# Constant multiplications on TensorE in the work phases, the residuals and the first steps of each attention

### What does this kernel compute?

```python
def hybrid_layer(...):                    # block one, twice
    h = rms_norm(x) * (1 + scale) + shift # modulation from c
    p = h @ w_in                          # 3088 columns
    # three mixers side by side, each with its own gates:
    #   sliding_window_attention (8 heads, 2 key heads, sinks)
    #   retention (4 heads, chunks of 128, a state carried from chunk to chunk)
    #   gated_linear_attention (4 heads, chunks of 64, a decay per token)
    return x + gate * rms_norm(y @ w_out)

def second_block(...):                    # block two: layer 0 even, layer 1 odd
    for l in range(2):
        y, yc = mixer_even(...) if l == 0 else mixer_odd(...)   # two attentions each
        x = x + g1 * rms_norm_2(y)
        x = x + g2 * rms_norm_2(swiglu(h))
        # the context tokens likewise, in the even layer alone
```

### What does the change do?

A helper multiplies the identity with 256 columns of the constants, both float32, into a bank of PSUM; nothing reads the result. `Work` and `Residual` run it a given number of times on TensorE into bank 7, and `Attention` runs it after the scores of its first steps into bank 6. It waits for nothing, and nothing waits for it but what follows on TensorE and the barrier at the end of a phase.

```diff
+        def keep_clock(pe, n, bank=7):
+            for _ in range(n):
+                pe.matmul(ps[:, bank, 0:2 * P], ident, con[:, 0:2 * P], start=True, stop=True)
...
 class Residual, class Work:
             def tensor(self, pe):
-                pass
+                keep_clock(pe, self.clock)
...
 class Attention, tensor:
                     if loop < n:
                         self.score(pe, loop)
+                    if loop < len(self.clock):
+                        keep_clock(pe, self.clock[loop], self.SUM_BANK)
```

More of the change, by code:

```diff
@@ L717, in build, with __init__ @@
         class Residual:
-            def __init__(self, gates, last=False):
+            def __init__(self, gates, last=False, clock=0):
+                self.clock = clock
                 self.gates, self.T, self.last = gates, len(gates), last
@@ L770, in build, with __init__ @@
             TURN_BANK, SUM_BANK = 7, 6
-            def __init__(self, steps, probs, probs_t, stats, neg_sinks=None, sinks=None, neg_lambda=None, squares=None):
-                self.squares = squares
+            def __init__(self, steps, probs, probs_t, stats, neg_sinks=None, sinks=None, neg_lambda=None, squares=None, clock=()):
+                self.squares, self.clock = squares, clock
                 self.steps, self.probs, self.probs_t, self.st = steps, probs, probs_t, stats
@@ L1168, in build, with __init__ @@
         class Work:
-            def __init__(self, act=None, dve=None, pool=None, sp=None):
+            def __init__(self, act=None, dve=None, pool=None, sp=None, clock=0):
+                self.clock = clock
                 none = lambda eng: None
@@ L1631, in layer_one @@
                                       dst=P1[:, t, AQ + j * P:AQ + (j + 1) * P], other=P1[:, t, AG + j * P:AG + (j + 1) * P]))
-            schedule.append(Attention(steps, probs1, probs1_t, stats, neg_sinks, sinks))
+            schedule.append(Attention(steps, probs1, probs1_t, stats, neg_sinks, sinks, clock=(0, 0, 6)))
             def dve(eng):
@@ L1644, in pool @@
                                       c1t("rkdecay").unsqueeze(2).to_broadcast([P, 4, 64]), ALU.mult)
-            schedule.append(Work(dve=dve, pool=pool))
+            schedule.append(Work(dve=dve, pool=pool, clock=13))
             groups = []
@@ L1663, in dve @@
                     dve_s.chain(ins)
-            schedule.append(Work(dve=dve))
+            schedule.append(Work(dve=dve, clock=6))
             groups = []
@@ L1690, in dve @@
                     eng.tensor_scalar(g_qh[:, h], gqT[:, :], c1t("gheads")[:, h:h + 1], None, ALU.mult)
-            schedule.append(Work(act=act, dve=dve))
-            schedule.append(Work(dve=lambda eng: eng.tensor_tensor(log_a, z_min, z_t, ALU.subtract)))
+            schedule.append(Work(act=act, dve=dve, clock=12))
+            schedule.append(Work(dve=lambda eng: eng.tensor_tensor(log_a, z_min, z_t, ALU.subtract), clock=2))
             schedule.append(Pieces([dict(ops=turn([log_a[:, tok(t)] for t in range(XT)]), dsts=[(0, P, log_a_tok[:, :, :])])]))
@@ L1709, in act @@
                 eng.activation(gla_decay[:, :], B[:, GLA_C - 1::GLA_C], ACT.Exp, scale=1.0 / GATE_NORM)
-            schedule.append(Work(dve=dve, act=act, pool=lambda eng: eng.memset(gla_s[:, 0], 0.0)))
+            schedule.append(Work(dve=dve, act=act, pool=lambda eng: eng.memset(gla_s[:, 0], 0.0), clock=2))
             schedule.append(Work(act=lambda eng: eng.activation(fac, dist, ACT.Exp, scale=-1.0 / GATE_NORM),
-                                 dve=lambda eng: eng.tensor_tensor(g_qe[:, :], gqT[:, :], fac2, ALU.mult)))
-            schedule.append(Work(dve=lambda eng: eng.tensor_tensor(g_kd[:, :], gkT[:, :], fac, ALU.mult)))
+                                 dve=lambda eng: eng.tensor_tensor(g_qe[:, :], gqT[:, :], fac2, ALU.mult), clock=2))
+            schedule.append(Work(dve=lambda eng: eng.tensor_tensor(g_kd[:, :], gkT[:, :], fac, ALU.mult), clock=2))
             schedule.append(Pieces([dict(ops=turn([g_kd[:, tok(t)] for t in range(XT)]), dsts=[(0, P, g_kdt[:, :, :])])]))
@@ L1729, in dve @@
                                                          op0=ALU.mult, op1=ALU.add))
-            schedule.append(Work(dve=dve))
+            schedule.append(Work(dve=dve, clock=15))
             groups = []
@@ L1772, in pool @@
                 ins.then_inc(rstd_ready.sem, 1)
-            schedule.append(Work(dve=dve, pool=pool, sp=prelude_sp))
+            schedule.append(Work(dve=dve, pool=pool, sp=prelude_sp, clock=66))
             schedule.append(FirstWeights())
@@ L1778, in layer_one @@
             schedule.append(Linear(a["w_out"][l], [(n * HALF, HALF, range(XT)) for n in range(2)], lambda t, c0, n: Y[:, t, c0:c0 + n]))
-            schedule.append(Residual([0] * XT))
+            schedule.append(Residual([0] * XT, clock=64))
         g_sub, g_ref, g_fac, g_ql, g_kl, g_mm, g_cp = (signal("gla_" + n) for n in ("difference", "distance", "factor", "q_level", "k_level", "scored", "placed"))
@@ L2016, in dve @@
                     dve_s.chain(rotate(eng, dve_s, x, x, *tables(64, t), 2, 2, 16, rope_tmp_even))
-            schedule.append(Work(dve=dve, sp=sp))
+            schedule.append(Work(dve=dve, sp=sp, clock=17))
             groups = []
@@ L2043, in layer_even @@
             steps = spread(steps, 4 * XT)
-            schedule.append(Attention(steps, probs2, probs2_t, stats, neg_sinks, sinks))
+            schedule.append(Attention(steps, probs2, probs2_t, stats, neg_sinks, sinks, clock=(7, 8)))
             schedule.append(Work(dve=lambda eng: eng.wait_ge(load_in.sem, loaded2)))
@@ L2060, in dve @@
                     dve_s.chain(rotate(eng, dve_s, x, x, *tables(32, t), 8, 2, 8, tmp_q))
-            schedule.append(Work(dve=dve))
+            schedule.append(Work(dve=dve, clock=24))
             for four in range(2):
@@ L2088, in layer_even @@
                     schedule.append(FirstWeights())
-                schedule.append(Attention(steps, probsb, probsb_t, stats))
+                schedule.append(Attention(steps, probsb, probsb_t, stats, clock=(6, 6)))
             schedule.append(MixTransposed(None, XT + CT, [PE_[:, :, kt * P:(kt + 1) * P] for kt in range(KT)]))
@@ L2093, in layer_even @@
                                    [jobs[0:2], jobs[2:4]]))
-            schedule.append(Residual([0] * XT + [1] * CT))
+            schedule.append(Residual([0] * XT + [1] * CT, clock=110))
             schedule.append(NormTransposed(True, 2, 3, (4, GROUP)))
@@ L2099, in layer_even @@
             schedule.append(FeedForward(a["ffn_w_in_2"][0], a["ffn_w_out_2"][0], XT + CT, [jobs[2 * p:2 * p + 2] for p in range(4)]))
-            schedule.append(Residual([2] * XT + [3] * CT))
+            schedule.append(Residual([2] * XT + [3] * CT, clock=85))
         def layer_odd():
@@ L2208, in layer_odd @@
             schedule.append(Attention(steps, probs3, probs3_t, stats, neg_lambda=neg_lam[:, 0:1],
-                                      squares=(headsq, headms, headr, diff_junk[:, :])))
+                                      squares=(headsq, headms, headr, diff_junk[:, :]), clock=(8, 8)))
             schedule.append(MixTransposed(lambda t, kt: PO[:, t, (kt * P if kt < 4 else 256 + kt * P):(kt * P if kt < 4 else 256 + kt * P) + P], XT,
```

### What does the profiler show before the change?

One profiled execution on the slowest core, in us unless ns is written; L12 is line 12 of the kernel. 1 busy time (PEld: TensorE's weight loads), 2 busy tenths in 40 slices (PEclk: granted clock), 3 DMA queues, 4 the chain that ended last, 5 costly groups with the idle time before them and its releaser, 6 DMA issues. The chain is left out here.

```text
span 2820.6 us, 32107 instructions
## 1 busy us (share of the span) xinstructions
PE 2358.5 (84%) x12450; PEld 1932.6 (69%) x12450; DVE 1385.2 (49%) x2051; ACT 869.0 (31%) x1568; POOL 1091.9 (39%) x793
## 2 busy tenths in 40 slices
PE   2888657988656878789859999999679899799997
PEld 2777435777435665456749898999668667588886
DVE  4775553895562866345854251323358774300012
ACT  2214113214113137365142121111231584422222
POOL 1433225433324334132264342333454243655444
PEclk9998668988668989789969999999889999899999
DMA  7441011540011330000513232323134000123331
GB/s 234 161 143 31 1 45 57 183 139 13 0 47 61 120 88 2 1 8 13 171 45 105 63 115 70 107 81 121 62 115 138 23 2 29 54 97 97 98 97 68
DMA packets 147727, 218.86 MB, mean 78 GB/s; under 512 B 18485, under 2 KB 71125, under 8 KB 147449
## 3 DMA queue, kind: packets, MB, share of 16 engines
q1 hardware_dynamic: 147576, 216.82, 24.3%
HBM read 214.69 MB, written 2.10 MB: 77 GB/s over the span
## 5 line engine op out<-in xcount | busy, mean ns | idle before, releaser
L284 POOL TENSOR_TENSOR w_lo<-w_raw,w_hi 128x1024 fp32r<-128x1024 f32 (+3 forms) x252 | 591.4, 2348 | 1049.0 <-ACT w_hi L277 1048.9
L277 ACT ACTIVATE w_hi<-w_raw 128x1024 fp32r<-128x1024 f32 (+3 forms) x252 | 255.4, 1016 | 1200.7 <-PE ps L297 997.4
L295 PE MATMUL ps<-w_hi,h_transposed 128*128 128x512 f32 (+3 forms) x1088 | 417.0, 383 | 51.5 <-POOL w_lo L284 23.4
L296 PE MATMUL ps<-w_lo,h_transposed 128*128 128x512 f32 (+3 forms) x1088 | 408.2, 375 | 0.0
L297 PE MATMUL ps<-w_hi,h_transposed 128*128 128x512 f32 (+3 forms) x1088 | 407.7, 375 | 0.0
L295 PE MATMUL ps<-h_transposed,w_hi 128*128 128x384 f32 (+1 forms) x1056 | 373.8, 354 | 2.4 <-issue 2.1
L297 PE MATMUL ps<-h_transposed,w_lo 128*128 128x384 f32 (+1 forms) x1056 | 373.1, 353 | 0.0
L296 PE MATMUL ps<-h_transposed,w_hi 128*128 128x384 f32 (+1 forms) x1056 | 373.1, 353 | 0.0
L355 DVE SCALAR_TENSOR_TENSOR mod_acc_aux<-w_raw,c_act,mod_acc_aux 128x512 f32<-128x512 f32 x280 | 275.8, 1010 | 45.8 <-DMA w_raw<-in_w_mod_dram 24.6
L295 PEld LDWEIGHTS ps<-w_hi,h_transposed 128*128 128x128 f32 x1088 | 212.5, 195 | 95.3 <-POOL w_lo L284 29.0
L1311 DVE TENSOR_TENSOR ffn_full<-ps,ffn_silu 128x768 f32<-128x768 f32 (+1 forms) x44 | 34.2, 819 | 420.6 <-PE ps L297 420.6
(11 more groups left out here) (303 smaller groups left out, 3641.2 us busy)
## 6 DMA issues: line engine op xcount, KB each, us to landing
w_raw<-in_ada_w_dram SPq DMA_DIRECT2D x96, 512.0 KB, 4.2
w_raw<-in_ffn_w_in_dram SPq DMA_DIRECT2D x88, 512.0 KB, 3.6
w_raw<-in_w_mod_dram SPq DMA_DIRECT2D x48, 512.0 KB, 4.7
w_raw<-in_ffn_w_out_dram SPq DMA_DIRECT2D x44, 512.0 KB, 3.6
w_raw<-in_w_in_dram SPq DMA_DIRECT2D x40, 512.0 KB, 4.5
w_raw<-in_w_out_dram SPq DMA_DIRECT2D x16, 512.0 KB, 4.5
w_raw<-in_od_w_in_dram SPq DMA_DIRECT2D x16, 512.0 KB, 4.7
mod_gain<-in_norm_g_dram SPq DMA_DIRECT2D x16, 256.0 KB, 4.0
```

The costliest lines, as they stand in the source:

```text
L277: act.activation(w_hi[:, i % 2, 0:k * n], w_raw[:, u % 4, 0:k * n], ACT.Copy).then_inc(w_hi_ready.sem, 1)
L284: pool.tensor_tensor(w_lo[:, i % 2, 0:k * n], w_raw[:, u % 4, 0:k * n], w_hi[:, i % 2, 0:k * n].bitcast(F32), ALU.subtract).then_inc(w_lo_ ...
L295: pe.matmul(acc, left[0], right[0], start=start, stop=False)
L296: pe.matmul(acc, left[0], right[1], start=False, stop=False)
```

### How fast was the old version?

| what | value |
|---|---|
| profiled execution | 2822.37 us, span 2820.6 us |
| TensorE multiplying | 2358.5 us, 84% of the span, 12450 instructions |
| VectorE | 1385.2 us, 49% |
| GpSimd | 1091.9 us, 39% |
| ScalarE | 869.0 us, 31% |
| TensorE clock granted, mean | 0.906 |
| TensorE waiting for normalized tiles (L524 on L489) | 141.3 us in 30 waits, the longest 27.2 us |

### What happened to the run time?

The kernel now needs 2.5% more time.

The changed kernel takes 2891.73 us, the median of four runs (2880.99 to 2895.79), against 2818.88 us before. The ratio is 1.0251, with a 95% interval of 1.0218 to 1.0283: it is slower by about 73 us. The profiled execution was the fastest of the four, 2880.99 us, so the sites in its trace add up to 59 us and not to 73.

A forecast was written before the change was run, and what follows sets the result against it. The prediction took VectorE, ScalarE and GpSimd to set the pace through barriers and normalized tiles where TensorE idles. About 86 us lost against about 58 us back gave net +28 us: 2845 us, range 2815 to 2872.

The forecast's parts named there:

- the side: Whole kernel: slower by over 0.3% at chance 0.78, within 0.3% at 0.08, faster by over 0.3% at 0.14.
- The cost of one product: Each added float32 product of 256 columns, two records, was to occupy TensorE for 0.43 us at full clock.
- The two runs of 66: In two Works, 66 products take 28.4 us where TensorE was idle for 16.5: 12 us too long, twice.
- when the products start: At the long counts, product time was set against TensorE's idle times, such as 28.4 us against 16.5.
- the 110: In one residual, 110 products take 47 us against 27.2 plus some 10 of staggered tiles: 10 us too long.
- the 85: In one residual, 85 products take 36.6 us against 21.3 plus the same 10: 5 us too long.
- the three 64s: In three residuals, 64 products take 27.5 us; last transposes came about 22 us in: about 6 us too long each.
- the gain behind the long counts: Transposes and first weights after each long idle time were to give back 12 us in all.
- The short counts: Smaller sites and attention steps were to lose 24 and 5 us; retention, gated phases and attentions to regain 26 and 20.
- the short Works: Smaller counts (13, 12, 15, 17, 24): 3 us too long each on average, eight sites, 24 us.
- The clock was mostly held in block one: Retention and gated phases: 25 to 30 us of work per layer at 0.50, about 13 us back each, 26 in all.
- the two latent attentions: Block two's attentions start cold: perhaps 20 us back together; added products in attention steps were to cost 5 us.

### Why was the prediction wrong?

The prediction had the side right (slower) and the size wrong: 28 us, up to 55, where 73 were measured.

**The main cause.** Seven of the added runs of products, 66 twice, 64 three times, 110 and 85, last longer than the waits they were put into. With these seven taken out the kernel took 2808.5 us, below the 2819.2 of before; with these alone it took 2901.5. They cost 82 us, and all the other counts together give back 11. For the seven the prediction had 57 us lost and 12 given back, 45 net; so most of the miss lies with them, in the two steps below that failed.

**The cost of one product was right.** The prediction read 0.43 us for a float32 product of 256 columns from the starts of two real ones. 85 of them took 36.96 us, 0.435 each. The Trainium skill, "FP8 and Floating Point Precision", TensorE Precision Notes, says that a true float32 product makes four passes through the array; an estimate from that page and the 2.4 GHz at which these ran is 4 x 256 / 2.4 = 427 ns, and the trace agrees.

**The two runs of 66 were right.** Against 16.5 us of idle time it said 12 us too long each; 11.2 and 11.2 were measured, after some 1.8 us that the warm transposes gave back.

**The step that failed: when the products start.** The prediction set the length of the products against TensorE's idle time, for the 110 "47 us against 27.2 plus some 10 us of staggered tiles, 10 too long", as if they began when TensorE's last real product ended. But ahead of a residual lies the barrier at the end of the phase before, and TensorE passes it only when ScalarE has arrived there too. Before the change this did not matter, since the wait at the barrier and the wait for the tiles were one idle time. ScalarE arrives late because the squares of the output rows belong to its part of that phase. In the timeline of ScalarE and VectorE after, ahead of the 110:

```profile
1423.93 1.05 ACT L737 ACTIVATE residual_junk<-y_tokens 128x1024 f32<-128x1024 f32 x1
...
1430.12 1.06 ACT L737 ACTIVATE residual_junk<-y_tokens 128x1024 f32<-128x1024 f32 x1
1431.08 0.19 ACT L737 ACTIVATION_READ_ACCUMULATOR residual_junk<-y_tokens 128x1 f32 x1
1431.34 2.36 DVE L747 TENSOR_TENSOR y_tokens<-y_tokens,gate_rows 128x1024 f32<-128x1024 f32 x2 [8.83 <-ACTq L245]
```

Six squares of 1.24 us each, from 1423.9 to 1431.3, and only then do VectorE and TensorE (1431.36) go on. So the 110 start 8 us late, and at a granted clock of 0.50 (1431 to 1435 us). Across that residual the later products moved by 22.8 us in place of 10; with the 110 alone in the kernel the same 22.8 showed, and the kernel took 2837.5 us.

The 22.8 us can be taken apart. The first product behind the transposes, before and after:

```profile
1454.51 0.66 PE L295 MATMUL ps<-h_transposed,w_hi 128*128 128x384 f32 x1 [2.14 <-issue]
```

```profile
1495.02 0.66 PE L300 MATMUL ps<-h_transposed,w_hi 128*128 128x384 f32 x1 [1.49 <-issue]
```

From the end of TensorE's last product ahead of the residual to this one, 48.8 us passed before and 71.6 after: 8.0 of wait, 50.2 of added products and 13.5 of what comes behind them. The sum had no wait, 47 of products, and by its 27.2 plus 10 left 11.6 for the rest. So of the 13 us too few, 8 are the late start, 3 the low clock, and 2 the work behind, which overlaps less than was thought.

Ahead of the other residuals the wait was 2.0 us, which the sum left out as well: the 85 cost 9.5 us in place of 5, the three 64s 7.7, 5.5 and 8.1 in place of 6 each. What else makes up these costs stays open.

**The second step that failed: the gain behind the long counts.** The prediction gave back 12 us for warm transposes and first weights after the long idle times. With the counts cut to what fits (34, 33, 40, 44) the kernel took 2804.4 us, 4 us less than without them, which the intervals don't tell apart. At the two Works the transposes are warm (32 in 3.71 us, 5.56 before) and 1.7 and 1.5 us come back. In the residual with six tiles that had the 110 the tiles come 2 us apart, and the block of transposes behind them is cold again, 5.43 us. In the last residual the block is warm (3.38 us, 5.62 before), but the products behind it then wait for GpSimd.

**The short counts gave back less than forecast.** The prediction had them lose 29 us and gain 46, a net gain of 17; 10.7 were measured. That the short Works cost 3 us each was near: 3.0, 3.7 and 2.8 were read at those with 15, 17 and 24. The clock was mostly held in block one, as forecast: records that ran at 0.50 ran at 1.00. But the short Works lose there by their own length much of what the products behind them gain: in the first layer the product after the Work with 15 came 3.0 us later, and the 11.9 us of work behind it shrank to 6.5. At the end of that phase the kernel after stood 4.2 us ahead of the kernel before, and so did the kernel with the long counts alone, without any of these; in the second layer the short counts gained about 4 us by the same comparison. The prediction had 4 us net for each layer (13 less 9), so one of the two came near it.

A clear gain shows in the two latent attentions, 5.9 and 4.5 us in the trace after (4.3 and 3.2 without the seven long counts, none with these alone). The timeline of TensorE after:

```profile
1200.30 4.54 PE L850 MATMUL ps<-latent_k_t,latent_q_heads_t 96*128 96x512 f32 x8 [3.55 <-ACTq L245]
1204.68 2.75 PE L240 MATMUL ps<-static_constants 128*128 128x256 f32 x12
1207.27 2.75 PE L850 MATMUL ps<-latent_k_t,latent_q_heads_t 96*128 96x512 f32 x8
1209.86 2.75 PE L240 MATMUL ps<-static_constants 128*128 128x256 f32 x12
```

The second step before:

```profile
1176.98 5.49 PE L844 MATMUL ps<-latent_k_t,latent_q_heads_t 96*128 96x512 f32 x8 [1.35 <-ACT att_probs_lat L930]
```

From the second step on, scores take 2.75 us; in the kernel before the second step still took 5.49 us, and the clock read 0.50 for the first 20 us of this attention. In the odd layer's attention the clock already read 1.00 before (2219 to 2231 us), and its (8, 8) only put what follows 2.9 us later. The Trainium skill, "TensorE: Matmul & The Clock Gate", What's actually happening, calls the low clock the default, which activity releases; the stretches here agree, 0.50 after idle times and 1.00 after work. Which of the short counts are worth keeping was not tried one by one.

### What carries over to other kernels?

Work that only fills an idle time has to be shorter than that time as measured from where the filling can start, not from where the engine stopped: a barrier in between belongs to neither. Take the cost of one such product from real ones of the same type and shape, multiply it out for each place, and stay below; a count that is too small costs little here (4 us between none and the fitted ones, within the noise), and the excess of one that is too large goes on the path. And ask first what the warm clock is to speed up: where transposes wait for tiles that another engine makes, or the products behind them do, it gives almost nothing.

### What did the runs show that was not expected?

A single stage can move by some microseconds with no change in it. The kernel in which only the 110 were kept had gained 6.7 us on the trace of before when it came to that residual, though nothing ahead of it was changed; its first attention alone came out 2 to 3 us shorter, where the clock read 1.00 from 252 to 256 us and still 0.50 in the kernel before, at the same work. Differences of that size at one place, in one trace, are not evidence for or against a count; what the seven long counts cost (76.0 us in the trace of the whole change, 82 by the medians with these counts alone) is far above it.

A clock that is higher in the mean says little: it was 0.906 before, 0.97 after in the slowed kernel, 0.938 and 0.958 in the two that were faster than before. In the kernel without the seven long counts the real multiplications kept TensorE for some 70 us less than before (2401.1 us busy, 113.9 of them added, against 2358.5), and the kernel gained 11.
